# First stage of an eight-core transformer block: x transposes moved ahead of the latent matmuls from tile 3 on, and the order of ScalarE and VectorE made steady from tile 5 on

### What is the reference?

```python
def rms_norm(x, g):
    xf = x.astype(jnp.float32)
    y = xf * lax.rsqrt(jnp.mean(xf * xf, axis=-1, keepdims=True) + EPS)
    return (y * g.astype(jnp.float32)).astype(x.dtype)

xn = rms_norm(h, norm1_g[l])
proj = xn @ w_in[l]
z_a, q, c_kv, q_idx, k_idx, w_idx, gates = jnp.split(proj, cuts, axis=-1)
...
y_b = indexer_sparse_attention(..., rms_norm(c_kv, kv_norm_g[l]), ..., k_idx, w_idx, ...)
```

### What was edited?

`TR_AT` is gone: for every k from 3 on, TensorE transposes tile k + 1 before the latent matmuls of tile k. VectorE's copy of the second half is now waited for just before the ninth latent matmul (kc = 8) and no longer before the first. ScalarE squares tiles 6, 7 and 8 in turns 3 and 4, and takes the roots of tiles 6 and 7 in turn 4; from turn 5 on its order is what it was. VectorE normalises tile 4 after its copy of tile 3 and not before it, and forms the mean of tiles 6, 7 and 8 at the end of turns 3, 4 and 5.

```diff
--- before.py
+++ after.py
@@ -552,12 +552,12 @@
                     last = pe.transpose(out=psb[half][:, k * 128:(k + 1) * 128], in_=xn[T % 2][:, kc * 128:(kc + 1) * 128], identity=identb[:])
                 last.then_inc(p_tr, 1)
 
-        TR_AT = {3: 8, 4: 12, 5: 12, 6: 8, 7: 8, 8: 6, 9: 4, 10: 2}
-
         def latents(k, lo, hi):
             for kc in range(lo, hi):
                 if k == 0 and kc % 4 == 0:
                     pe.wait_ge(d_wk[kc // 4], 16)
+                if kc == 8:
+                    pe.wait_ge(v_ev, k + 1)
                 last = pe.matmul(ps[2 + k % 4][:, :], lhsT=xg[k // 4 % 2][:, kc, k % 4 * 128:(k % 4 + 1) * 128], rhs=Wk[:, kc, 0:512],
                                  start=kc == 0, stop=kc == 15)
             if hi == 16:
@@ -575,26 +575,20 @@
                 last.then_inc(p_ct, 1)
             if k == 0:
                 pe.wait_ge(a_ev, 1)
-                pe.wait_ge(v_ev, 1)
                 latents(0, 0, 8)
                 x_transposes(1)
                 latents(0, 8, 12)
                 pe.wait_ge(a_ev, 2)
-                pe.wait_ge(v_ev, 2)
                 latents(1, 0, 12)
                 latents(0, 12, 16)
                 latents(1, 12, 16)
-            elif k + 1 < 32 and k not in (1, 2) and k not in TR_AT:
+            elif k + 1 < 32 and k not in (1, 2):
                 x_transposes(k + 1)
             if 2 <= k < 32:
                 pe.wait_ge(a_ev, k + 1)
-                pe.wait_ge(v_ev, k + 1)
                 if k >= 4:
                     pe.wait_ge(v_cn, k - 3)
-                latents(k, 0, TR_AT.get(k, 16))
-                if k in TR_AT:
-                    x_transposes(k + 1)
-                    latents(k, TR_AT[k], 16)
+                latents(k, 0, 16)
             if k in (1, 2):
                 x_transposes(k + 1)
             if k >= 4 and k % 4 == 0 and k <= 32:
@@ -888,10 +882,10 @@
         square_x(0, 0)
         root_x(0)
         for k in range(-1, 37):
-            if 2 <= k <= 4:
+            if k in (2, 3):
                 square_x(k + 2, k - 1)
-            if k in (2, 4, 5):
-                root_x(k + 2)
+            if k == 2:
+                root_x(4)
             if k + 1 < 32:
                 T = k + 1
                 act.wait_ge(p_tr, 2 * T + 1)
@@ -903,12 +897,10 @@
                 square_x(k + 2, 0)
             if k < 2 or k == 3:
                 root_x(k + 2)
-            if k == 4:
-                square_x(7, 3)
             if 0 <= k - 1 < 32:
                 T = k - 1
                 act.wait_ge(p_ckv, T + 1)
-                act.wait_ge(a_sq, k + 3 if k < 4 else min(k + 4, 32) if k != 5 else 8)
+                act.wait_ge(a_sq, k + 3 if k < 5 else min(k + 4, 32))
                 if T:
                     act.wait_ge(a_sqc, T)
                 act.activation(out=sqj[:, 0:512], in_=ps[2 + T % 4][:, :], func=AF.Square, accum_out=ssc[:, T:T + 1]).then_inc(a_sqc, 1)
@@ -920,8 +912,13 @@
                 T = k - 2
                 act.wait_ge(v_mc, T + 1)
                 act.activation(out=rsc[:, T:T + 1], in_=rsc[:, T:T + 1], func=AF.Sqrt).then_inc(a_rc, 1)
-            if k == 5:
-                square_x(8, k)
+            if k == 3:
+                square_x(6, 3)
+            if k == 4:
+                square_x(7, 4)
+                root_x(6)
+                square_x(8, 4)
+                root_x(7)
             if k >= 5:
                 if k + 4 < 32:
                     square_x(k + 4, k)
@@ -1073,10 +1070,8 @@
         dve.wait_ge(d_g1, 16)
         norm_x(0)
         for k in range(-1, 36):
-            if 2 <= k <= 5:
+            if k in (2, 3):
                 mean_x(k + 2)
-            if k == 2:
-                norm_x(4)
             if k + 1 < 32:
                 T = k + 1
                 dve.wait_ge(p_tr, 2 * T + 2)
@@ -1086,7 +1081,7 @@
                 dve.tensor_copy(out=xg[T // 4 % 2][:, 8:16, T % 4 * 128:(T % 4 + 1) * 128], in_=psb[1][:, 0:1024].rearrange("p (a b) -> p a b", a=8)).then_inc(v_ev, 1)
             if k < 2:
                 mean_x(k + 2)
-            if k + 2 < 32 and k != 2:
+            if k + 2 < 32:
                 norm_x(k + 2)
             if 0 <= k - 3 < 32:
                 T = k - 3
@@ -1098,7 +1093,7 @@
                 if T >= 2:
                     dve.wait_ge(p_ct, T - 1)
                 dve.scalar_tensor_tensor(out=cn[T % 2], in0=ps[2 + T % 4][:, :], scalar=rsc[:, T:T + 1], in1=kvg, op0=ALU.mult, op1=ALU.mult).then_inc(v_cn, 1)
-            if 5 <= k and k + 3 < 32:
+            if 3 <= k and k + 3 < 32:
                 mean_x(k + 3)
             if 0 <= k - 1 < 32:
                 T = k - 1
```

### Where does the old version spend its time?

One profiled execution on the slowest core, in us unless ns is written; L12 is line 12 of the kernel. 1 busy time (PEld: TensorE's weight loads), 2 busy tenths in 40 slices (PEclk: granted clock), 3 DMA queues, 4 the chain that ended last, 5 costly groups with the idle time before them and its releaser, 6 DMA issues.

```text
span 2814.1 us, 53521 instructions; the slowest of 8 cores (2807.3 to 2814.1 us)
## 1 busy us (share of the span) xinstructions
PE 2718.5 (97%) x18530; PEld 1414.4 (50%) x18530; DVE 1404.7 (50%) x2576; ACT 1123.1 (40%) x2000; POOL 160.3 (6%) x139
## 2 busy tenths in 40 slices
PE   5799999999999999999999999999999999999998
PEld 2454333333333458888888444444444444444443
DVE  3673377895877968888877232240021012102106
ACT  3682588777775137777788000030000000000002
POOL 1021000000000000000000000000000100000000
PEclk9999999999999999999999999999999999999999
DMA  7477176566556863432234999966837558573682
GB/s 202 151 210 140 43 118 119 111 116 120 113 97 121 159 145 55 85 85 55 47 81 43 187 166 173 161 115 83 105 50 85 63 73 105 60 96 44 82 109 120
DMA packets 343521, 301.91 MB, mean 107 GB/s; under 512 B 90848, under 2 KB 307936, under 8 KB 335968
## 3 DMA queue, kind: packets, MB, share of 16 engines
q0 software_dynamic: 213200, 147.43, 42.0%
q1 hardware_dynamic: 130064, 151.06, 19.1%
HBM read 383.49 MB, written 50.33 MB: 154 GB/s over the span
## 4 chain that ended last, share of the span: by engine, by line
PE 91%; issue 3%; DVE 2%; ACT 2%; DMA 2%; DVEq 0%; ACTq 0%; POOL 0%; SPq 0%; POOLq 0%
PE ps L108 50%; PE ps L646 16%; PE ps L761 5%; PE ps L747 4%; PE ps L729 4%; PE ps L643 3%; PE ps L561 3%; PE ps L665 3%; PE ps L683 2%; DMA arena<-w_ck 1%; PE ps L552 1%; DMA arena<-x_all 1%; ACT arena L983 1%; DVE arena L1285 1%; ACT arena L1015 0%
## 5 line engine op out<-in xcount | busy, mean ns | idle before, releaser
L108 PE MATMUL ps<-arena 128*128 128x512 bf16 (+1 forms) x8128 | 1470.4, 339 | 8.9 <-DVE arena L1353 4.5
L108 PEld LDWEIGHTS ps<-arena 128*128 128x128 bf16 x8128 | 720.1, 98 | 729.7 <-issue 16.0
L646 PE MATMUL ps<-arena 128*128 128x512 bf16 x2048 | 462.7, 379 | 2.3 <-ACT arena L961 1.6
L1172 DVE TENSOR_SCALAR_CACHE_REDUCE arena<-arena 128x512 bf16<-128x512 f32 (+7 forms) x160 | 418.0, 2613 | 50.2 <-DMA arena<-arena 30.5
L983 ACT ACTIVATE arena<-ps,arena 128x512 bf16<-128x512 f32 x576 | 361.0, 691 | 121.3 <-PE ps L665 121.3
L1015 ACT ACTIVATE arena<-ps 128x512 bf16<-128x512 f32 x576 | 338.2, 599 | 102.3 <-PE ps L747 75.1
L1036 ACT ACTIVATE arena<-ps 128x512 f32<-128x512 f32 x88 | 52.5, 597 | 795.9 <-PE ps L108 795.9
L1353 DVE TENSOR_TENSOR arena<-ps,arena 128x512 bf16<-128x512 f32 x88 | 60.9, 692 | 541.9 <-PE ps L108 541.8
L646 PEld LDWEIGHTS ps<-arena 128*128 128x128 bf16 x2048 | 190.6, 98 | 246.6 <-issue 34.5
L1285 DVE TENSOR_TENSOR arena<-arena 128x512 bf16<-128x512 bf16 x576 | 233.3, 419 | 62.4 <-ACT arena L1015 40.4
L761 PE MATMUL ps<-arena 128*128 128x129 bf16 x2304 | 229.5, 221 | 12.0 <-DVE arena L1285 11.0
(11 more groups left out here) (136 smaller groups left out, 1547.1 us busy)
## 6 DMA issues: line engine op xcount, KB each, us to landing
arena<-w_in POOLq DMA_DIRECT2D x22, 2048.0 KB, 22.0
arena<-x_all SPq DMA_DIRECT2D x38, 1024.0 KB, 7.1
arena<-w_ff_gate POOLq DMA_DIRECT2D x22, 1024.0 KB, 15.5
arena<-w_ff_up POOLq DMA_DIRECT2D x22, 1024.0 KB, 20.4
arena<-w_ff_down POOLq DMA_DIRECT2D x12, 1536.0 KB, 22.2
g_s<-arena SPq DMA_DIRECT2D x64, 256.0 KB, 3.7
arena<-g_s SPq DMA_DIRECT2D x64, 256.0 KB, 9.9
v_s<-arena SPq DMA_DIRECT2D x32, 256.0 KB, 3.2
```

The costliest lines, as they stand in the source:

```text
L108: last = pe.matmul(out, lhsT=lhsT(kc), rhs=rhs(kc), start=kc == 0, stop=kc == n - 1)
L646: mm = pe.matmul(ps[6 + u % 2][:, :], lhsT=WF[u // 8 % 2][:, kc, c * 128:(c + 1) * 128], rhs=xnT[:, kc, th * 512:(th + 1) * 512], start=kc ...
L1172: dve.tensor_scalar(out=Mtm[:, 0:nk], in0=sc[:, 0:nk], scalar1=mid[:, c], scalar2=0.0, op0=ALU.is_gt, op1=ALU.add, accum_out=cnt[:, cc]).t ...
```

### How fast was the old version?

| | |
|---|---|
| median of 3 runs | 2819.0 us (2815.04 to 2823.2) |
| profiled execution | 2815.14 us |
| its span on the slowest core | 2814.1 us |
| spans of the eight cores | 2807.3 to 2814.1 us |
| granted TensorE clock, mean by core | 0.994 to 0.996 of full speed |
| TensorE matmul busy | 2718.5 us (97%) |
| VectorE / ScalarE busy | 1404.7 us (50%) / 1123.1 us (40%) |

### What did the forecast say?

In tiles 3 to 10 no engine is full and a ring of waits bounds the pace. Eight turns fall from 67.8 us to 42.4 plus 4 us, 21 us less: 2798 us, from 2790 to 2812.

### Did it help?

The kernel now needs 0.62% less time.

The changed kernel is faster: its time over that of the kernel before is 0.9938, with a 95% interval of 0.9924 to 0.9953, that is 13 to 21 us less, 17.5 us at the middle, or about 2801.5 us against 2819.0 us. The median over all its runs, 2806.59 us, is raised by executions in which one die ran at a lower clock; the ratio leaves those out. The profiled execution took 2797.06 us, with spans of 2787.5 to 2796.0 us on the eight cores.

The account below looks back on a forecast made before the run.

Parts of the forecast that it names:

- A ring of waits: Tiles 3 to 10: matmuls ahead of the transposes, copy and normalisation are paid in series; eight turns take 67.8 us.
- The pace reached: Tiles 3 to 10 take the pace from tile 11 on: 8 x 4.83 + 2 x 1.87 = 42.4 us.
- The start: First turns of tiles 3 to 10: 4 us added for later normalisation, root after square and partly low clock.
- a normalisation that comes after the copy: At the start, the first transposes wait for a normalisation placed after VectorE's copy; part of the 4 us added.
- a root behind a square: In ScalarE's turn 4 a root follows a square; part of the 4 us added for the start.
- a clock still partly low: At the start of tiles 3 to 10 the clock is partly low; part of the 4 us added.
- The wait at the ninth matmul: The moved wait for the second half's copy matters only in the first three tiles; under 1 us.
- How much of it reaches the end: All 21 us lie on the path that sets the end; the program behind the stage is bound by TensorE.
- The strongest way to the other side: VectorE's ring makes tiles 3 to 31 turn at some 6.6 us; about 7 us more, 2826 us; slower 0.03.

### Why the forecast held, and which sizes in it were off

**The main cause.** Before the change no engine was full while tiles 3 to 10 were worked on (TensorE 34.34 of 50 us). A ring of waits set the pace: the latent matmuls of a tile wait for normalised latents that VectorE makes only after it has normalised the next x tile, which it does after copying the transposes out, and those lay behind 2 to 12 latent matmuls of the previous tile. Eight turns took 67.8 us (from 50.30 to 118.14 us). With the transposes ahead of the matmuls, TensorE works on latents while VectorE copies and normalises, and the eight turns take 46.0 us (from 51.28 to 97.27 us). That the place of the transposes gives the gain was shown from three sides. Moved alone, with everything else as before, it gave 0.9914 of the time (0.9882 to 0.9947). With all other edits of the change but the transposes back at their old places, the kernel took 1.0007 of the time before (0.9994 to 1.0021). And with the transposes behind four matmuls in tiles 11 to 30 too, each undisturbed turn took the 6.59 us that this place had cost at tile 9 in place of 4.83 us, and the kernel grew by about 42 us.

**A part that the forecast did not name: the clock inside the ring.** These lines are from the chain of waits of the kernel before (start us, us; L561 the latent matmuls, L552 the x transposes).

```profile
50.30 3.57 PE ps L561 x8
53.88 1.72 PE ps L552 x16
...
61.62 4.24 PE ps L561 x12
...
71.41 2.75 PE ps L561 x12
74.16 0.91 PE ps L552 x16
...
79.59 3.42 PE ps L561 x8
...
88.59 1.89 PE ps L561 x8
```

The same eight matmuls took 3.57 and 3.42 us or 1.89 us, the same twelve 4.24 or 2.75 us; the granted clock was 0.75 from 50.30 to 61.62 us and 1.00 from 71.41 to 79.59 us. By these rows at least 5.5 us of the 67.8 us (an estimate) were the ring's own matmuls and transposes at the lower of the two levels, while TensorE stood idle for 18.4 us. The forecast took this in without naming it, since its later pace of 4.83 us was read at a clock of 1.00.

**The pace reached: right.** The forecast took the later turn of 4.83 us, plus 1.87 us for the keys of each fourth tile, for the new pace of tiles 3 to 10. The turns from tile 7's transposes on took 4.73 and 4.80 us.

**The start: right in sum, in part by luck.** To the 42.4 us of eight turns at that pace the forecast added 4 us, a lump without a working of its own, for a normalisation that comes after the copy, a root behind a square, and a clock still partly low. The measured eight turns are 3.6 us over 42.4 us. The first took 7.08 in place of 4.83 us: the transposes took 1.88 in place of 1.05 us (the granted clock of this turn was 0.79), and the normalisation of tile 5 took 3.75 in place of 2.35 us beside GpSimd's copy. The second took 7.53 us, of which 1.87 us are the keys, and the third 5.27 us. In the second VectorE stood idle 2.74 us, since ScalarE took the root of tile 6 only after squaring tile 7; with that root taken first, 0.73 us of the wait were left, and tiles 3 to 12 took 49.1 in place of 50.7 us. So the clock and the root came as named, but 1.4 of the 3.6 us came from GpSimd's copy, which the forecast had not counted here.

**The wait at the ninth matmul: as small as forecast.** The change also lets TensorE wait for VectorE's copy only at the ninth matmul; under 1 us was expected of it, in the first three tiles. In the trace of the changed kernel the first matmul of tile 0 waits for weights from DMA until 19.67 us and those of tile 1 stand behind another such wait, until 31.30 us; VectorE's copies of these tiles had ended at 17.95 and 28.03 us. The latents of tile 2 start at 41.23 us, released by ScalarE's copy of the first half, which ends at 41.08 us; VectorE's copy of the second half ends at 41.22 us and would have released them at nearly the same moment. From tile 3 on the transposes that stand ahead of the matmuls wait for the same copy.

**How much of it reaches the end: a little too high.** The forecast passed all 21 us to the end, to 2798 us. The stage ends 20.3 us sooner on the median core, and this stays so through the attention (its last matmul is 20.3 us sooner), but the last matmul of the program is only 18.6 us sooner, and the timed runs give 17.5 us (13 to 21). What takes the 1.7 us between the attention and the end stays open. With the transposes moved alone nothing of the kind is lost (24.6 us sooner behind the stage, 24.3 us at the last matmul). The start of the stage differs too: in the changed kernel's profiled execution tile 3 was normalised 1.0 us later than in that of the kernel before, and from tile 3 to tile 12 the median core took 50.7 in place of 71.7 us, 21.0 us less.

**The strongest way to the other side: it did not happen, and the trace shows why.** The fear was that VectorE's ring, hardly shorter than TensorE's turn, would lose ground each time GpSimd copies a tile aside, so that every turn would take some 6.6 us; the forecast put that at 7 us more in all. That sum is off: 28 turns of 6.6 us are 184.8 us, and before the change they took 67.8 us, 20 more turns of 4.83 us and five groups of keys of 1.87 us, together 173.8 us, so the price by its own figures was 11 us. VectorE lost ground once after the change, at tile 5. In each later collision GpSimd paid: the timeline of the changed kernel has first a pair in the old manner and then one in the new.

```profile
54.07 1.90 POOL L476 COPY arena<-arena 128x2048 bf16<-128x2048 bf16 x1 [34.09 <-DVE arena L1081]
...
54.36 3.75 DVE L1067 SCALAR_TENSOR_TENSOR arena<-arena 128x2048 bf16<-128x2048 f32 x1 [0.17 <-DVE arena L1063]
```

```profile
99.50 2.35 DVE L1067 SCALAR_TENSOR_TENSOR arena<-arena 128x2048 bf16<-128x2048 f32 x1 [0.17 <-DVE arena L1063]
99.56 4.04 POOL L476 COPY arena<-arena 128x2048 bf16<-128x2048 bf16 x1 [17.36 <-ACT arena L895]
```

At 54 us GpSimd's copy starts 0.29 us ahead of the normalisation, takes its 1.90 us, and VectorE takes 3.75. At 99 us VectorE is 0.06 us ahead, takes its 2.35 us, and GpSimd takes 4.04; no engine waits for this copy.

**What the forecast did not see.** It counted the later normalisation and the root behind a square as part of the price of the change. They were not needed for the gain: in the kernel with only the transposes moved, tiles 3 to 12 took 48.6 us, in the full change 50.7 us. Some 1.5 of these 2 us came back with the root of tile 6 taken ahead of the square; where the rest arises is not shown.

### What carries over to other kernels?

Where no engine is full, look for the ring: list what each engine's next step waits for until a name comes back, and take out of it the work that need not be there, here the latent matmuls ahead of the transposes. A pace that the same program reaches in a later stretch is a good price for what the new order will give, plus a few microseconds for the first turns. When a change has several edits, run the one on the ring alone: here it gave all of the gain, and in the traces the rest cost some 2 us.

### What did the runs show of the hardware?

Two large operations on SBUF, VectorE's normalisation (two operands in SBUF, 2.35 us alone) and GpSimd's copy (1.89 us alone), do not share their time when they meet: the one that started first kept its own duration, and the other took its own and about what was left of the first (3.75 and 4.04 us above). A start 0.06 us sooner or 0.29 us later decided which engine lost 1.4 us or more. It was so at each of the 336 meetings on all cores of the six traces: where the copy started first, it took 1.89 or 1.90 us and the normalisation 3.26 to 3.94 us; where the normalisation started first, it took 2.35 us and the copy 3.45 to 4.05 us. The page "SBUF — State Buffer" of the Trainium skill, section "Who interferes with whom", says that a VectorE instruction with two SBUF inputs contends with a GpSimd instruction that reads SBUF, and that issue order decides who blocks; the two pairs of rows agree. What released GpSimd's copy decided the order here: in the slow ring and at the start it was VectorE's own copy, just ahead of its normalisation, and at the steady pace ScalarE's copy, a moment after the normalisation had begun.
